# A decoder's second mixer: two heads at once with scores side by side, and the output projection and norm of the neighbouring tiles inside a tile's attention

### Which function is being tuned?

```python
z = rmsnorm(h, g_mix[l]) @ w_in[l]
z_tok, z_mem = z[..., :TOK_WIDTH], z[..., TOK_WIDTH:]       # 512 | 512
...
q = rmsnorm(z_tok.reshape(B, S, FOX_HEADS, FOX_HEAD_DIM), g_fox_q[l - N_A])
tok = fox_attention(q, k_all, v_all, f_q, f_all, q_pos, k_pos).reshape(B, S, TOK_WIDTH)
...
qm = rmsnorm(z_mem.reshape(B, S, MEM_HEADS, MEM_HEAD_DIM), g_mem_q[l])
mo = mem_attention(qm, mem_k[l], mem_v[l]).reshape(B, S, MEM_WIDTH)
h = h + jnp.concatenate([tok, mo], axis=-1) @ w_out[l]
h = h + swiglu(rmsnorm(h, g_ffn[l]), w_gu[l], w_down[l])

def fox_attention(q, k, v, f_q, f_k, q_pos, k_pos):
    ...
    s = jnp.einsum('bqhd,bkhd->bhqk', qi, k).astype(jnp.float32) * scale
    s = s + (fqi[..., :, None] - fk_t[..., None, :])
    mask = k_pos[None, :] <= pi[:, None]
    p = jax.nn.softmax(jnp.where(mask, s, -jnp.inf), axis=-1)
    return jnp.einsum('bhqk,bkhd->bqhd', p.astype(v.dtype), v)
```

### What does the change do?

The eight input chunks go in the order 4 to 7, then 0 to 3, so that the memory queries come first, and the memory attention of the four memory heads is laid between the last four chunks. A block of attention now is two heads by 128 keys: two score matmuls in a row, on rows 0 to 63 and 64 to 127 of the array, into two banks, then two exponentials and the values of both; scores run one block ahead. Finished heads are turned (transposed) pair by pair. The output projection of tile J - 1 is put into the attention of tile J, in half chunks of four matmuls, and so is the norm of tile J + 1; the last tile's projection stands behind the attention. The slots in the attention become "narrow": bank 4 alone for what took turns in ALL, in another order, one after every fourth pair. To make room, buffers move (queries and concatenated heads share QC, twofold; the P and bias tiles lie on the staging buffers), and the slots' score buffer tmpS is single instead of double.

```diff
@@ -156,6 +156,17 @@
 FOB = (5,)
 WIDE = (0, 1, 2, 3, 4, 5, 6, 7)
 LONG = (6, 7)
+SUMS = (6,)
+SIDE = (4,)
+SCORE = ((2, 3), (0, 1))
+CHUNKS = (4, 5, 6, 7, 0, 1, 2, 3)
+IPB = {4: 0, 5: 1, 6: 2, 7: 3, 0: 0, 1: 1, 2: 0, 3: 1}
+NSQ = {0: (0, 1, 4, 5), 1: (12, 13, 16, 17), 2: (20, 21, 24, 25)}
+NSUM = {0: 9, 1: 22, 2: 30}
+OPG = {(1, o): o for o in range(8)}
+OPG.update({(2, o): o * 3 // 2 for o in range(8)})
+OPG.update({(3, o): 2 * o for o in range(8)})
+OPS = {(J, g): o for (J, o), g in OPG.items()}
...
+    QC = [sb("QC%d" % i, [128, 8, 512], BF16, a) for i in range(2)]
+    Pm1 = [sb("Pm1%d" % i, [128, 2, 512], BF16, [place["stg%d" % i]]) for i in range(2)]
+    PT = [sb("PT%d" % i, [128, 512], BF16, [place["stg%d" % (i // 2)] + i % 2 * 1024]) for i in range(4)]
+    lo = [place["stg2"], place["stg2"] + 2048]
+    biasJs = [sb("biasJ%d" % i, [128, 16, 8], F32, lo) for i in range(2)]
+    otok = sb("otok", [128, 4, 128], BF16, lo)
...
+    tmpS = sb("tmpS", [128, 192], F32, [place["vecs"] + V_GMK * 4])
+    biasbs = [sb("biasb%d" % i, [128, 17, 8], F32, [place["cst"] + C_BT * 4 + i * 544]) for i in range(2)]
...
-    BLOCKS = [[(J, h, kc) for h in range(8) for kc in range(4 * J + 4)] for J in range(4)]
+    BLOCKS = [[(c, kc) for c in range(4) for kc in range(4 * J + 4)] for J in range(4)]
+
+    def turned(J, k):
+
+        c, over_ = divmod(k - 2, 4 * J + 4)
+        return c - 1 if over_ == 0 and 1 <= c <= 3 else None
...
+        def narrow_slot():
+            s = count["slot"]
+            count["slot"] += 1
+            step_bias(s, SIDE)
+            step_scores(s - 1, SIDE)
+            step_values(s - 2)
+            step_transposes(s, SIDE)
+
...
-            def scores(J, h, kc):
-                key = ("at", J, h, kc)
-                bk = B.take(ALL, key)
-                c, hp = h // 2, slice((h % 2) * 64, (h % 2) * 64 + 64)
+        def project_chunk(J, c):
+            key = ("ip", 1, J, c)
+            bk = B.take((IPB[c],), key)
+            w.wait_ge(*B.empty(key))
+            for kk in range(8):
+                w.wait_ge(*T.at("xn", (("mix", 1, J), kk)))
+                mm = e.matmul(bk[:, :], lhsT=w1in[:, kk, c * 128:(c + 1) * 128], rhs=X1[:, kk, :],
+                              start=kk == 0, stop=kk == 7)
+            mm.then_inc(*B.full(key))
+
+        def scores(J, k):
+            c, kc = BLOCKS[J][k]
+            nq0 = max(0, kc - 4 * J) * 128
+            diagonal = kc >= 4 * J
+            pair = []
+            for hh in range(2):
+                key = ("at", J, 2 * c + hh, kc)
+                bk = B.take((((3, 7) if k == 0 else SCORE[k % 2])[hh],), key)
+                pair.append((key, bk))
+            for key, bk in pair:
                 w.wait_ge(*B.empty(key))
-                w.wait_ge(*B.drained(("ip", 1, J, c)))
-                nq0 = max(0, kc - 4 * J) * 128
-                diagonal = kc >= 4 * J
+            w.wait_ge(*B.drained(("ip", 1, J, c)))
+            for hh, (key, bk) in enumerate(pair):
+                hp = slice(hh * 64, hh * 64 + 64)
                 mm = e.matmul(bk[:, nq0:512], lhsT=KTp[kc // 4][hp, c, (kc % 4) * 128:(kc % 4 + 1) * 128],
-                              rhs=qT[hp, c, nq0:512], start=True, stop=not diagonal, skip_group_check=True)
-                if diagonal:
-                    w.wait_ge(*T.at("later", 0))
-                    mm = e.matmul(bk[:, nq0:nq0 + 128], lhsT=ident_b, rhs=later_b[:, :], start=False, stop=True, skip_group_check=True)
-                mm.then_inc(*B.full(key))
-
-            blocks = BLOCKS[J]
-            scores(*blocks[0])
-            scores(*blocks[1])
-            for k, (_, h, kc) in enumerate(blocks):
-                if k + 2 < len(blocks):
-                    scores(*blocks[k + 2])
+                              rhs=CAT[(1, J)][hp, c, nq0:512], start=True, stop=not diagonal, skip_group_check=True)
+                if not diagonal:
+                    mm.then_inc(*B.full(key))
+            if diagonal:
+                w.wait_ge(*T.at("later", 0))
+                for key, bk in pair:
+                    e.matmul(bk[:, nq0:nq0 + 128], lhsT=ident_b, rhs=later_b[:, :], start=False, stop=True,
+                             skip_group_check=True).then_inc(*B.full(key))
+
+        def values(J, k):
+            c, kc = BLOCKS[J][k]
+            nq0 = max(0, kc - 4 * J)
+            last = kc == 4 * J + 3
+            for hh in range(2):
+                h = 2 * c + hh
                 ka = ("ac", J, h)
                 if kc == 0:
                     B.take(LONG, ka)
                     w.wait_ge(*B.empty(ka))
                 acc = B.t(ka)[:, 0:260].rearrange("p (q e) -> p q e", q=4)
-                nq0 = max(0, kc - 4 * J)
                 w.wait_ge(*B.drained(("at", J, h, kc)))
                 for tq in range(nq0, 4):
                     mm = e.matmul(acc[:, tq, :], lhsT=PT[PTS[(J, h, kc)]][:, tq * 128:(tq + 1) * 128],
                                   rhs=Vp[kc // 4][:, kc % 4, h, :], start=kc == 0 and tq == nq0, stop=kc == 4 * J + tq,
                                   skip_group_check=True)
-                if kc < 4 * J + 3:
-                    mm.then_inc(*T.inc("pt_done", (J, h, kc)))
-                else:
+                if last:
                     mm.then_inc(*B.full(ka))
-                if k % 8 == 7:
-                    slot()
-            mem_scores(1, J, 0)
-            for tp in range(2):
-                key = ("ot", J, tp)
-                B.take(ALL, key)
+                elif hh:
+                    mm.then_inc(*T.inc("pt_done", (J, c, kc)))
+
+        def turn(J, c):
+            key = ("ot", J, c)
+            B.take(SIDE, key)
+            w.wait_ge(*B.empty(key))
+            w.wait_ge(*B.drained(("ac", J, 2 * c)))
+            w.wait_ge(*B.drained(("ac", J, 2 * c + 1)))
+            for tq in range(4):
+                tr = e.transpose(B.tb(key)[:, tq * 128:(tq + 1) * 128], otok[:, tq, :], ident_b)
+            tr.then_inc(*B.full(key))
+
+        def out_part(i, c, half, pool):
+            key = ("op", 1, i, c)
+            bk = B.t(key) if half else B.take(pool, key)
+            if half == 0:
                 w.wait_ge(*B.empty(key))
-                for t2 in range(2):
-                    tq = tp * 2 + t2
-                    for c in range(4):
-                        o = (t2 * 4 + c) * 128
-                        w.wait_ge(*B.drained(("ac", J, 2 * c)))
-                        w.wait_ge(*B.drained(("ac", J, 2 * c + 1)))
-                        tr = e.transpose(B.tb(key)[:, o:o + 128],
-                                         otok[:, tq, 2 * c:2 * c + 2, :].rearrange("p a d -> p (a d)"), ident_b)
-                tr.then_inc(*B.full(key))
-            mem_prompt(1, J)
-            if J == 3:
+                w.wait_ge(T.sem("w1out"), 32)
+            for kk in range(4) if half else range(4, 8):
+                w.wait_ge(*B.drained(("ot", i, kk) if half else ("mn", 1, i, kk - 4)))
+                mm = e.matmul(bk[:, :], lhsT=w1out[:, kk, c * 128:(c + 1) * 128], rhs=CAT[(1, i)][:, kk, :],
+                              start=kk == 4, stop=kk == 3, skip_group_check=True)
+            if half:
+                mm.then_inc(*B.full(key))
+
+        w.wait_ge(T.sem("w1in"), 32)
+        for J in range(4):
+            for g, c in enumerate(CHUNKS):
+                project_chunk(J, c)
+                if g:
+                    head_norm_sum(1, J, CHUNKS[g - 1])
+                if g == 1 and J:
+                    turn(J - 1, 3)
+                if g >= 4:
+                    mem_values(1, J, g - 4)
+                if 3 <= g < 7:
+                    mem_scores(1, J, g - 3)
+            scores(J, 0)
+            head_norm_sum(1, J, CHUNKS[7])
+            nb = len(BLOCKS[J])
+            for k in range(nb):
+                if k + 1 < nb:
+                    scores(J, k + 1)
+                if turned(J, k) is not None:
+                    turn(J, turned(J, k))
+                if k % 4 < 2 and (J, k // 4) in OPS:
+                    out_part(J - 1, OPS[(J, k // 4)], k % 4, SIDE)
+                if J < 3 and k == NSUM[J]:
+                    norm(("mix", 1, J + 1))
+                if k % 4 == 3:
+                    narrow_slot()
+                values(J, k)
+        for c in range(8):
+            out_part(3, c, 0, (0, 1, 2, 3))
+            if c == 0:
+                turn(3, 3)
+            out_part(3, c, 1, (0, 1, 2, 3))
+            if c == 4:
                 norm(("ffn", 1, 0))
...
+        def block(J, k):
+            c, kc = BLOCKS[J][k]
+            nq0 = max(0, kc - 4 * J) * 128
+            for hh in range(2):
+                h = 2 * c + hh
                 key = ("at", J, h, kc)
-                nq0 = max(0, kc - 4 * J) * 128
                 w.wait_ge(*B.filled(key))
                 w.wait_ge(*T.at("biasJ", J))
-                if PTB[(J, h, kc)] is not None:
-                    w.wait_ge(*pt_done(PTB[(J, h, kc)]))
+                if k < 2:
```

(231 more changed lines are left out.)

93 lines of the change are left out of this document (36 added, 57 removed).

### Where does the old version spend its time?

How to read it: one execution, slowest core, us unless ns; L and a number is a source line. 1 busy time by engine, 2 the same in 40 slices (tenths; PEclk the granted TensorE clock), 3 DMA queues, 4 the chain that set the end, 5 groups by cost and what they waited for, 6 DMA issues and landing times.

```text
span 2361.3 us, 43389 instructions; the slowest of 8 cores (2348.1 to 2361.3 us)
## 1 busy us (share of the span) xinstructions
PE 2053.4 (87%) x15272; PEld 1062.7 (45%) x15272; DVE 979.5 (41%) x1970; ACT 901.5 (38%) x1645; POOL 458.5 (19%) x516
## 2 busy tenths in 40 slices
PE   4567788899899999677787979979979999999898
PEld 2333334454455545344442534525534554544565
DVE  2434445544443455446523131231143455435545
ACT  1244445213234323234364545646544332342211
POOL 0021113111123222211210202102212323320110
PEclk9678879999999999878778595585579999999999
DMA  9622226978576765665620403424436767765893
GB/s 210 161 36 42 40 37 81 140 94 119 75 122 100 115 93 82 97 124 119 123 37 1 65 9 51 60 30 71 61 57 94 118 101 116 108 90 81 144 177 74
DMA packets 188170, 209.81 MB, mean 89 GB/s; under 512 B 13132, under 2 KB 125900, under 8 KB 187963
## 3 DMA queue, kind: packets, MB, share of 16 engines
q0 software_dynamic: 173152, 175.29, 51.5%
q1 hardware_dynamic: 14811, 31.74, 3.9%
HBM read 360.69 MB, written 20.51 MB: 161 GB/s over the span
## 4 chain that ended last, share of the span: by engine, by line
PE 77%; ACT 7%; DVE 6%; issue 5%; DMA 3%; POOL 1%; ACTq 0%; DVEq 0%; SPq 0%; POOLq 0%
PE bank L713 27%; PE bank L729 13%; PE bank L936 6%; PE bank L691 5%; PE bank L639 4%; PE bank L957 4%; PE bank L477 3%; PE bank L853 3%; PE bank L607 2%; PE bank L457 2%; DMA stg<-xp 2%; ACT rstd L1040 2%; PE bank L940 1%; ACT sq L1068 1%; DVE xn L1417 1%
## 5 line engine op out<-in xcount | busy, mean ns | idle before, releaser
L713 PE MATMUL bank<-xn,wgu 128*128 128x512 bf16 (+1 forms) x3520 | 666.9, 349 | 8.9 <-DVE biasb L1502 4.0
L713 PEld LDWEIGHTS bank<-xn,wgu 128*128 128x128 bf16 x3520 | 311.6, 98 | 331.1 <-issue 18.5
L1480 DVE TENSOR_TENSOR hT<-bank,hT 128x512 f32<-128x512 f32 (+1 forms) x560 | 321.6, 607 | 94.8 <-PE bank L729 46.4
L729 PE MATMUL bank<-aT,wdn 128*128 128x512 bf16 (+1 forms) x1760 | 340.2, 351 | 15.3 <-DVE hT L1480 12.6
L1570 DVE TENSOR_TENSOR aT<-bank,sg 128x512 bf16<-128x512 f32 (+1 forms) x220 | 134.0, 611 | 480.4 <-PE bank L713 261.2
L1992 POOL DMA_INDIRECT Vr<-cv,idx x128 | 123.6, 966 | 795.8 <-PE bank L610 388.9
L729 PEld LDWEIGHTS bank<-aT,wdn 128*128 128x128 bf16 x1760 | 155.5, 98 | 181.2 <-issue 29.7
L1150 ACT ACTIVATE sg<-bank 128x512 f32<-128x512 f32 (+1 forms) x220 | 116.3, 533 | 272.1 <-PE bank L713 267.3
L1359 ACT ACTIVATE PT<-bank,biasJ 128x512 bf16<-128x512 f32 (+1 forms) x320 | 192.6, 620 | 56.4 <-PE bank L940 18.5
L936 PE MATMUL bank<-qT,KTp 64*128 64x512 bf16 (+1 forms) x320 | 171.7, 541 | 0.0
L1511 DVE COPY KTg<-bank 128x1024 bf16<-128x1024 bf16 x144 | 99.2, 689 | 164.6 <-PE bank L639 164.6
(11 more groups left out here) (252 smaller groups left out, 2287.6 us busy)
## 6 DMA issues: line engine op xcount, KB each, us to landing
wgu<-w_gu POOLq DMA_DIRECT2D x88, 512.0 KB, 13.5
wdn<-w_down POOLq DMA_DIRECT2D x20, 1024.0 KB, 10.1
stg<-xp SPq DMA_DIRECT2D x16, 512.0 KB
y_p<-stg SPq DMA_DIRECT2D x16, 512.0 KB
wmkv<-w_mkv POOLq DMA_DIRECT2D x4, 1024.0 KB, 33.9
mks<-cmk POOLq DMA_DIRECT2D x16, 256.0 KB, 5.6
mvs<-cmv POOLq DMA_DIRECT2D x16, 256.0 KB, 4.4
Kr<-cmk POOLq DMA_DIRECT2D x16, 256.0 KB
```

The costliest lines, as they stand in the source:

```text
L713: mm = e.matmul(bk[:, 0:n], lhsT=WGU[l][s][:, kk, half, jj * 128:(jj + 1) * 128], rhs=xn[i][:, kk, :], start=kk == 0, stop=kk == 7)
L729: mm = e.matmul(bk[:, 0:n], lhsT=wd[:, jj, c * 128:(c + 1) * 128], rhs=aT[AT[p][i]][:, jj, :], start=jj == 0, stop=jj == nj - 1)
L1480: e.tensor_tensor(out=hT[i][:, c, :], in0=B.t(key)[:, 0:n], in1=hT[i][:, c, :], op=ALU.add).then_inc(*B.drain(key))
```

### How fast was the old version?

| | |
|---|---|
| time, median of 3 runs | 2363.15 us (2361.91 to 2374.61) |
| span of the profiled execution, slowest core | 2361.3 us, just under the lowest timed run, 2361.91 us |
| span over the 8 cores | 2348.1 to 2361.3 us |
| busy: TensorE, VectorE, ScalarE, GpSimd | 2053.4, 979.5, 901.5, 458.5 us |
| chain that ended last, by engine | PE 77%, ACT 7%, DVE 6%, issue 5%, DMA 3% |
| in that chain: FFN matmuls (L713, L729) | 27% and 13% |
| in that chain: scores (L936), values (L957) | 6% and 4% |
| in that chain: input and output projections (L477, L691) | 3% and 5% |

### What did the forecast say?

TensorE was taken to bound the second mixer, nearly always busy in its attention at half clock. The terms 62 + 44 + 24 + 37 - 65 - 5 - 15 gave 82 us less, about 2281; 2283 us was expected, within 2225 to 2340.

### Did it help?

The kernel now needs 5.0% less time.

The changed kernel takes 2243.86 us (median of 4 runs, 2241.14 to 2262.58) against 2364.29 us before (2361.91 to 2374.61): ratio 0.9502, 95% interval [0.9463, 0.9542], so 120 us less. The forecast was 2283 us within 2225 to 2340.

The account below looks back on a forecast made before the run.

Parts of the forecast that it names:

- The overlap: Second mixer's attention: two heads' scores overlap on the row halves, a pair costing 1.21 us of TensorE, not 1.74; 62 us saved.
- The clock: Output projection inside the attention: 37 us saved outside, 65 us charged inside for matmuls at the lower clock.
- The laying-in: Memory attention inside the input projection saves 44 us, norm beneath three attentions 24; norm sums cost 5, narrow bank 15.
- The norm's sums: Norm laid into the attentions: its sums were charged 5 us.
- narrow banks: Attention: one bank shared by slots, turned tiles, norm and projection, with scores one block ahead, costs about 15 us.
- The feared opposite case: Attention: paired scores run serially, projection costs double, 40 slots wait 60 us; about 2398 us; slower by over 0.5%: 0.06.

### Why was the prediction right on the direction and too small in the gain?

**The main cause is the two heads' scores side by side.** With the two heads' scores (and their values) moved apart again and everything else of the change kept, the kernel took 2358.32 us, against 2243.86 with the change and 2363.20 before: 114 of the 119 us are gone. The pairs do two things, and the second was not foreseen.

*The overlap.* The prediction said that a pair, if it overlapped, would cost 1.21 us of TensorE at 1.2 GHz instead of 1.74, some 62 us in all. It overlaps: at that clock the profile gives two 64-row matmuls of 512 columns 0.61 us together, what one of them took before. With the output projection kept outside the attention, pairing alone took the kernel from 2342.54 to 2261.67 us, 81 us. The fourth tile's attention, at a clock of 0.51 and 0.53, fell from 146.0 to 113.2 us, 0.51 us for each of its 64 pairs where 0.45 had been assumed for a full and 0.30 for a diagonal one. This step was right in its mechanism and 19 us too small. One thing that it left out is the values: a full pair with its values took 1.09 us and not 1.21, as the eight value matmuls in a row took 0.55 us and not 0.68. The page "TensorEngine Tiling (Array Packing)" of the Trainium skill, section "Key Properties", says that different tiles of the array can load weights and multiply in parallel; with two matmuls in the 0.61 us of one, the trace agrees.

*The clock, the step that failed.* The prediction charged the output projection inside the attention 65 us, its matmuls at the lower clock, against 37 us saved outside: a net loss of 28. With pairs, moving it in took the kernel from 2261.67 to 2243.86 us, a gain of 18. Without pairs it went the forecast way: from 2342.54 to 2358.32 us, a loss of 16. The granted clock tells the two apart. In the attentions of tiles 1 to 3 it was, on the profiled core,

| | projection outside | projection inside |
|---|---|---|
| heads apart | 0.54, 0.52, 0.51 | 0.64, 0.58, 0.52 |
| heads side by side | 0.64, 0.67, 0.53 | 0.86, 0.81, 0.84 |

The other cores agree: in the window of the fourth tile's attention all eight had 0.81 to 0.89 with both parts, 0.52 to 0.66 with pairs alone, 0.52 to 0.60 with the projection alone, 0.50 to 0.53 with neither.

Taking in 192 projection matmuls cost TensorE 61.4 more busy us in the attentions with the heads apart (405.5 against 344.1), and only 12.4 side by side (259.3 against 246.9), as the scores and values around them then ran mostly at 2.4 GHz as well. The wrong step was to take the 0.50 of the trace before as given for whatever would be put into that stretch. The error is 46 us: forecast 28 lost, measured 18 gained. Why the chip grants the clock so stays open; the runs show only which mixtures had it.

*The laying-in, too large.* The prediction summed 44 us for memory attention inside the input projection and 24 for the norm inside the attention, less 5 for the norm's sums and 15 for narrow banks: 48 net. With the heads apart and the output projection outside, so that only this part of the change was left, the kernel took 2342.54 us, 21 less than before. The stretches between attentions gave 54.8 us (68 forecast), and the attentions took 37.0 back (20 forecast), of which 31.1 us were new idle time of TensorE. The norm's sums were 10.7 us and not 5, and the slots' transposes waited only 6.3 us behind their own scores. The prediction had no term for two longer waits, by the profile: 12.5 us of values for an accumulator to be emptied, as two heads now end together, and 13.1 us at the starts of the attentions behind the norm of the last input chunk. No run undid one of them alone. The memory attention itself is worth having inside: put behind the input projection again, it cost 59 us, more than the 44 forecast. The clock of that stretch before the fourth attention then fell from 0.95 to 0.74; that run also moved the norm of the last input chunk before the first scores.

The sum as measured, in this order and rounded: 21 + 81 + 18 = 120 us, where the prediction had 48 + 62 - 28 = 82. It had 27 us too much for the laying-in, 19 too little for the pairs and 46 too little for the projection, which leaves 38 us between forecast and result. That the time fell inside the stated range is in part luck, as the first miss hid a part of the other two: with 27 us more from the laying-in it would have been about 2217 us, by this estimate below the range. The order matters to the terms: with the projection already inside, pairing is worth 114 us and not 81.

The feared opposite case, scores that run one after the other with a projection at double cost, is nearly the kernel with heads apart. It took 2358.3 us, and not the 2398 that was put beside it. The laying-in with its narrow slots gained 21 us where that case had 3 (44 + 24 - 5 - 60), and moving the projection in cost 16 us where it had 38.

### What carries over to other kernels?

Matmuls that fill only half of the rows belong in neighbouring pairs on the two halves, into two banks: here it halved their time at both clocks. Where a long stretch of such small matmuls runs at half clock, do not price what is moved into it at that clock: try the dense work inside together with the pairs, as the two together brought 0.81 to 0.86 here where neither brought more than 0.67 on the profiled cores. And a rearrangement should be charged with idle time beside the work it moves, here 31 us: look for buffers that now fall due together and for work that now starts before its input is ready.

### What did the runs show of the hardware?

- Busy time by itself did not keep TensorE's clock. Before, it was busy for 138.8 of 141.2 us in the fourth attention at 0.50, the 1.2 GHz level; in the changed kernel it was busy for 96.6 of 120.4 us at 0.84, most of it at 2.4 GHz. The page "TensorE: Matmul & The Clock Gate" of the Trainium skill, section "Part 1: The HAM clock gate", ties the clock to how busy the array has been recently; taken as the busy share of the profile this differs from the measurement, and the measurement decides.
- A larger share of idle time does not tell the kernels apart either. With pairs and the projection outside, TensorE was busy for 77% and 80% of the second and third attention at 0.64 and 0.67; with the projection inside, for 77% and 81% at 0.86 and 0.81. So here the kinds of matmul matter: side by side or alone, with dense 128-row ones among them or not. How the two add up inside the chip was not measured.
- At 1.2 GHz a 64-row score of 512 columns held TensorE for 0.54 us alone, and 0.54 to 0.57 us for two side by side, from one start to the next. At 2.4 GHz it was 0.32 us for one (1195.71 to 1196.03 us, with the heads apart and the projection outside) and 0.32 for two (1579.85 to 1580.17 us in the changed kernel). A 128-row projection matmul of as many columns took 1.66 us for four at 1.2 GHz, 0.415 each (1575.49 to 1577.15 in the timeline above). So, as an estimate, a score standing alone among 128-row matmuls costs about 0.12 us more than such a projection matmul, and a pair pays that once. The Trainium skill, "TensorEngine Tiling (Array Packing)", "Key Properties", says that a change of tiling mode drains TensorE; no run here takes that cost apart.
